# One program block, a reordered chain ahead of the expert loop, and a tail on TensorE and ScalarE

**Profile.** The page is one execution under the profiler, slowest core; times in us unless marked ns, Lnnn a source line. Parts: engine busy times, 40 slices in busy tenths (PEclk is TensorE's granted clock), DMA queues, the critical chain, the costliest instruction groups (busy, mean ns, idle before and its releaser), DMA issues. The chain is left out here.

```text
span 1798.9 us, 23178 instructions
## 1 busy us (share of the span) xinstructions
PE 1639.1 (91%) x8903; PEld 708.0 (39%) x8904; DVE 504.8 (28%) x1278; ACT 281.6 (16%) x554; POOL 104.5 (6%) x169
## 2 busy tenths in 40 slices
PE   4899999999998987999999999999999999999950
PEld 2467555473444443333333333333333333333310
DVE  6367435130432556211111111111101111111118
ACT  3110000241223221111111111111111111111110
POOL 6001000410301000100000000000000000000010
PEclk9889999997999996999999999999999999999985
DMA  9996878941679324979989999999999999999953
GB/s 300 387 339 236 301 281 300 279 135 67 235 275 388 114 93 188 351 278 424 422 345 365 423 423 422 423 422 423 422 423 422 423 423 422 423 422 423 422 216 127
DMA packets 125302, 593.75 MB, mean 330 GB/s; under 512 B 13737, under 2 KB 18633, under 8 KB 66201
## 3 DMA queue, kind: packets, MB, share of 16 engines
q1 hardware_dynamic: 105840, 547.95, 76.3%
q0 software_dynamic: 9136, 24.54, 4.3%
q10 hardware_dynamic: 10274, 20.53, 3.2%
HBM read 565.78 MB, written 27.16 MB: 330 GB/s over the span
## 5 line engine op out<-in xcount | busy, mean ns | idle before, releaser
L2353 PE MATMUL bank<-ring,BC 128*64 128x512 f32 x2176 | 497.2, 595 | 33.0 <-DMA ring<-in_exp_w_up 32.1
L2353 PEld LDWEIGHTS bank<-ring,BC 128*64 128x64 f32 x2176 | 178.9, 137 | 344.8 <-issue 268.0
L2370 PE MATMUL bank<-ring,BC 128*64 128x512 f32 x1088 | 241.0, 595 | 0.0
L2257 DVE TENSOR_TENSOR BC<-BC,bank 64x512 f32<-64x512 f32 x34 | 23.5, 692 | 508.3 <-ACT BC L2293 508.3
L2328 PE MATMUL bank<-H,BC 128*64 128x512 f32 x560 | 151.6, 599 | 1.9 <-DVE slot_f L2240 1.9
L2370 PEld LDWEIGHTS bank<-ring,BC 128*64 128x64 f32 x1088 | 75.1, 137 | 140.0 <-issue 135.9
L1901 PE MATMUL bank<-ring,MT 128*128 128x512 f32 x224 | 101.3, 606 | 1.0 <-issue 0.8
L1809 PE MATMUL bank<-ring,MT 128*128 128x512 f32 x192 | 85.4, 598 | 1.0 <-ACT X L713 1.0
L2293 ACT ACTIVATE BC<-bank 64x512 f32<-64x512 f32 x34 | 20.0, 589 | 401.0 <-PE bank L2353 401.0
L2328 PEld LDWEIGHTS bank<-H,BC 128*64 128x64 f32 x560 | 42.6, 136 | 90.5 <-issue 87.7
L2332 PE MATMUL bank<-H,BC 32*64 32x512 f32 x280 | 75.2, 613 | 0.0
(11 more groups left out here) (522 smaller groups left out, 1461.3 us busy)
## 6 DMA issues: line engine op xcount, KB each, us to landing
ring<-in_exp_w_gate SPq DMA_DIRECT2D x128, 1024.0 KB, 21.6
ring<-in_exp_w_up SPq DMA_DIRECT2D x128, 1024.0 KB, 23.5
ring<-in_exp_w_down SPq DMA_DIRECT2D x128, 1024.0 KB, 20.3
ring<-in_ada_w SPq DMA_DIRECT2D x96, 1024.0 KB, 7.5
ring<-in_w_in SPq DMA_DIRECT2D x20, 1024.0 KB, 9.0
y_dram<-BC ACTq DMA_DIRECT2D x68, 256.0 KB, 7.9
ring<-in_w_out SPq DMA_DIRECT2D x16, 1024.0 KB, 10.5
y_dram<-X POOLq DMA_DIRECT2D x4, 1024.0 KB, 11.5
```

The lines of the kernel that those rows point to most:

```text
L2257: V.tensor_tensor(AC[hi, :], SG[hi, :], bank[hi, 2, :], ALU.mult).then_inc(S("act_ready"), 1)
L2353: mm = pe.matmul(bank[64 * i:64 * i + 64, 2, :], xT[:, q // 2, k % 4, 64 * (q % 2):64 * (q % 2) + 64], ring[:, j, 512 * (k % 4):512 * (k % ...
L2370: mm = pe.matmul(bank[64 * (c % 2):64 * (c % 2) + 64, 4 + c // 2, :], aT[:, j, :], ring[:, 8 + j, 512 * c:512 * c + 512], start=(j == 0), ...
```

**Starting point.**

| what | us |
|---|---|
| median of 3 runs (1798.17 to 1803.77) | 1801.05 |
| the profiled execution: its own time | 1801.02 |
| its span | 1798.9 |
| TensorE busy | 1639.1 (91%) |
| VectorE busy | 504.8 (28%) |
| ScalarE busy | 281.6 (16%) |
| first expert matmul, start | 716.58 |
| TensorE waits for conditioning weights, 40 to 200 us | 4.5 |

**Reference program.**

```python
x  = layernorm(ALPHA * x + g1 * (mixed @ w_out)) * ln1_g + ln1_b
h2 = layernorm(x) * (1 + sc2) + sh2
# router: best of 4 groups, then the best 2 of its 8 experts
g_logits = h2 @ rg_w + rg_b          # softmax, top 1
e_logits = h2 @ re_w + re_b          # within the group: softmax, top 2, renormalised
comb = one_hot(group) * (g_val * within)          # [T, 32]
act = silu(h2 @ w_gate[e]) * (h2 @ w_up[e]) * comb[:, e]
f   = sum_e act @ w_down[e]                       # 32 experts, FE = 512
y   = layernorm(ALPHA * x + g2 * f) * ln2_g + ln2_b
```

**Patch.** The three blocks become one: each engine goes from its router code into the loop and the tail without a common end. The chunk order and TensorE's order in the first projections change. The sample rows' moments and h2 are computed earlier. The second prompt block's h2 is made by TensorE (a diagonal of `rho` times H plus the rank-four rest) and copied by ScalarE; VectorE keeps the first block's. The counts of tokens per expert take five wider matmuls in place of ten. The blocks that each expert needs come from one compare and one reduction. The block table, the integer slots and the expert weights `cwt` are computed after the first selection. The five matmuls on `ones` before the loop are gone; twenty come after the loop. In the tail TensorE weights and adds the two gathered results with diagonals `DW`, and ScalarE sums squares in place of `bn_stats`.

```diff
-        plan += [("adaq", j, x) for x in range(8)] + [("qkv", 3, j - 1)]
+        plan += [("adaq", j, x) for x in range(4)] + [("qkv", 3, j - 1)] + [("adaq", j, x) for x in range(4, 8)]
...
+        def moe_dve(dve, rows_done, go, end_of, first_of, behind, lg, gm, m1, m2):
+            V = nc.vector
...
+            dve.nop().then_inc(S("ys_dve"), 1)
+            select(0)
+            rows_done(2)
+            rows_done(3)
+            after = RT[0:NBLK, 0, 0, :]
+            go(V.tensor_scalar(after, end_of[0:NBLK, :], rc[0:NBLK, R_P:R_P + 1], None, ALU.is_le),
+               V.tensor_scalar(rsm[:, 6, 0, 0:2], slot_f[:, 2, :], 4.0, rc[:, R_Q:R_Q + 1], ALU.mult, ALU.add),
+               V.tensor_scalar(rsm[:, 6, 1:3, 0:2], slot_f[:, 0:2, :], float(SLOTS), None, ALU.add),
+               V.tensor_scalar(behind[0:1, 0:1], end_of[0:1, E - 1:E], float(E), None, ALU.subtract))
+            V.tensor_reduce(xf[0:NBLK, 0:1].unsqueeze(2), after.unsqueeze(1), AX.X, ALU.add).then_inc(S("xf_ready"), 1)
+            rows_out(0)
+            dve.wait_ge(S("xf_ps"), since("xf_ps") + 1)
+            go(V.tensor_scalar(xf[0:1, :], bank[0:1, 3, 0:NBLK], E - 1.0, None, ALU.min))
+            V.tensor_copy(rint[0:1, 0:1], behind[0:1, 0:1]).then_inc(S("rint_ready"), 1)
...
+            turned_out(0)
+            go(V.tensor_copy(slot_i[:, 0:2, :], rsm[:, 6, 1:3, 0:2]), V.tensor_copy(slot_i[:, 2, :], rsm[:, 6, 0, 0:2]))
+            select(1)
+            V.tensor_tensor(rsm[:, 1, :, :], lg, gm.to_broadcast([P, 3, NEG]), ALU.subtract).then_inc(S("lg_sub"), 1)
...
+            for b in range(3):
+                for i in range(2):
+                    V.tensor_scalar(DW[:, b, i, :], ident, cwt[:, b, i:i + 1], None, ALU.mult).then_inc(S("dw_ready"), 1)
...
+            pe.wait_ge(S("g2_ready"), 5)
+            pe.wait_ge(S("h2a_ready"), since("h2a_ready") + 4)
+            pe.wait_ge(S("h2_ready"), 4)
+            gather(0)
+            pe.wait_ge(S("xf_ready"), since("xf_ready") + 1)
+            pe.matmul(bank[0:1, 3, 0:NBLK], xf[0:NBLK, 0:1], ident[0:NBLK, 0:NBLK], start=True, stop=True)\
+              .then_inc(S("xf_ps"), 1)
+            turn(0)
+            pe.wait_ge(S("rint_ready"), since("rint_ready") + 3)
+            expert_loops(pe, body)
+            tail_pe(pe)
...
+        def tail_pe(pe):
+            pe.wait_ge(S("dw_ready"), 6)
+            for i in range(4 * WARM):
+                pe.matmul(bank[:, 6, :], ones, H[:, 0, 0:512], start=True, stop=True)
+            for b in F_ORDER:
+                pe.wait_ge(S(f"y_in{b}"), 32)
+                for q, at in enumerate(Y_BANKS[b]):
+                    if b == 1 and q == 3:
+                        pe.wait_ge(S("mom_read"), 1)
+                    for i in range(2):
+                        y = Y[:, b, i, 512 * q:512 * q + 512]
+                        mm = pe.matmul(bank[:, at, :], DW[:, b, i, :], y, start=(i == 0), stop=(i == 1))
+                    mm.then_inc(S("y_ps"), 1)
+                if b == 0:
+                    pe.wait_ge(S("x_sq"), 1)
+                    pe.matmul(bank[:, 7, 0:2], Q4, mq[:, 16:18], start=True, stop=True).then_inc(S("smp_mom"), 1)
...
+        def tail_act(act):
+            act.wait_ge(S("x_sum"), 1)
+            nc.scalar.activation(Yq[1], xq, ACT.Square, accum_out=mq[:, 17:18]).then_inc(S("x_sq"), 1)
...
+            for b in range(2):
+                for q in range(4):
+                    c = slice(512 * q, 512 * q + 512)
+                    act.wait_ge(S("x_sum"), 2 + 4 * b + q)
+                    nc.scalar.activation(Y[:, b, 1, c], X[:, b, c], ACT.Square, accum_out=S2[:, b, 1, q:q + 1])\
+                      .then_inc(S("x_sq"), 1)
+                act.wait_ge(S("ln_var"), LN_DONE["ln2"] + 2 + b)
+                nc.scalar.activation(M2[:, b, 4:5], M2[:, b, 3:4], ACT.Sqrt).then_inc(S("ln_std"), 1)
...
+            def add(n, y, at, gain, x, total):
+
+                dve.wait_ge(S("y_ps"), n)
+                go(V.tensor_tensor(y, bank[:, at, :], gain, ALU.mult))
+                V.scalar_tensor_tensor(out=x, in0=x, scalar=ALPHA, in1=y, op0=ALU.mult, op1=ALU.add, accum_out=total)\
+                 .then_inc(S("x_sum"), 1)
+
+            def block(b):
+
+                for q in range(4):
+                    c = slice(512 * q, 512 * q + 512)
+                    add(Y_FROM[b] + q + 1, Y[:, b, 0, c], Y_BANKS[b][q], G2[:, c], X[:, b, c], S2[:, b, 0, q:q + 1])
+                m = M2[:, b, :]
+                dve.wait_ge(S("x_sq"), 5 + 4 * b)
+                go(V.tensor_reduce(m[:, 0:2].unsqueeze(2), S2[:, b, :, :], AX.X, ALU.add))
...
+            add(1, Yq[0], 7, G2s, xq, mq[:, 16:17])
+            dve.wait_ge(S("smp_mom"), 1)
...
+            block(0)
+            block(1)
...
+                nc.scalar.mul(DR, ident, rho[:, 1:2]).then_inc(S("dr_ready"), 1)
+                for i in range(4):
+                    act.wait_ge(S("h2a_ps"), since("h2a_ps") + i + 1)
+                    nc.scalar.copy(H[:, 1, 512 * i:512 * i + 512], bank[:, 4 + i, :]).then_inc(S("h2a_ready"), 1)
...
+                last_block(7, 1, lambda: moments(6, 2, 2))
...
+                dve.wait_ge(S("ms_root"), since("ms_root") + 2)
+                go(V.reciprocal(sm[:, 10:11], sm[:, 11:12]),
+                   V.scalar_tensor_tensor(out=hs_q, in0=xs, scalar=sm[:, 6:7], in1=Ss, op0=ALU.subtract, op1=ALU.mult))
+                V.scalar_tensor_tensor(out=hs_q, in0=hs_q, scalar=sm[:, 10:11], in1=Shs, op0=ALU.mult, op1=ALU.add)\
+                 .then_inc(S("hs_ready"), 1)
...
-                for i in range(8):
-                    b, q = i // 4, i % 4
-                    z = H[:, b, 512 * q:512 * q + 512]
-                    dve.wait_ge(S("k4_ps"), since("k4_ps") + i + 1)
-                    stt(z, z, rho[:, b:b + 1], bank[:, H2_BANKS[i], :], ALU.mult, ALU.add).then_inc(S("h2_ready"), 1)
-
+                def rows_done(q):
+
+                    z = H[:, 0, 512 * q:512 * q + 512]
+                    dve.wait_ge(S("k4_ps"), since("k4_ps") + q + 1)
+                    stt(z, z, rho[:, 0:1], bank[:, H2_BANKS[q], :], ALU.mult, ALU.add).then_inc(S("h2_ready"), 1)
+
+                rows_done(0)
+                rows_done(1)
...
+                rank = bank[:, L_BANK, 0:96].rearrange("p (b e) -> p b e", b=3)
+                count, base = bank[:, L_BANK, 96:128], RT[:, 9, :, :]
+                xe, end_of, first_of, behind = (xt[:, i, :] for i in range(4))
+                go(V.tensor_tensor(xk, spread(count, 5), spread_mid(rc[:, R_T:R_LTS], E), ALU.is_ge))
+                go(V.tensor_reduce(xe.unsqueeze(2), xk, AX.X, ALU.add))
+                go(V.tensor_tensor_scan(end_of, ones[:, 0:E], xe, 0.0, ALU.mult, ALU.add))
+                go(V.tensor_tensor(first_of, end_of, xe, ALU.subtract))
                 go(V.scalar_tensor_tensor(out=base, in0=spread_mid(first_of, 3), scalar=float(SLOTS), in1=rank,
                                           op0=ALU.mult, op1=ALU.add))
-                go(V.tensor_tensor(M1, M1, base, ALU.mult), V.tensor_tensor(M2, M2, base, ALU.mult))
-                go(V.tensor_reduce(slot_f[:, :, 0:1], M1, AX.X, ALU.add), V.tensor_reduce(slot_f[:, :, 1:2], M2, AX.X, ALU.add))
-
-                go(V.tensor_scalar(rsm[:, 6, 0, 0:2], slot_f[:, 2, :], 4.0, rc[:, R_Q:R_Q + 1], ALU.mult, ALU.add))
-                go(V.tensor_copy(slot_i[:, 0:2, :], slot_f[:, 0:2, :]),
-                   V.tensor_copy(slot_i[:, 2, :], rsm[:, 6, 0, 0:2]),
-                   V.tensor_tensor(RQ[0:1, :, :], spread_mid(end_of[0:1, :], NBLK), spread(rc[0:1, R_J:R_J + NBLK], E),
-                                   ALU.is_le))
-
-                go(V.tensor_reduce(xf[0:1, :].unsqueeze(2), RQ[0:1, :, :], AX.X, ALU.add))
-                go(V.tensor_scalar(xf[0:1, :], xf[0:1, :], E - 1.0, None, ALU.min))
-                go(V.tensor_copy(rint[0:1, 0:1], inc[0:1, E - 1:E]),
-                   V.tensor_copy(rint[0:1, I_EXPERT:I_EXPERT + NBLK], xf[0:1, :]),
-                   V.tensor_copy(rint[0:1, I_FIRST:I_FIRST + E], first_of[0:1, :]))
+                both = RT[:, 6:8, :, :]
+                go(V.tensor_tensor(both, both, spread_mid(base.rearrange("p b e -> p (b e)"), 2)
+                                   .rearrange("p i (b e) -> p i b e", b=3), ALU.mult))
+                go(V.tensor_reduce(slot_f[:, :, :].rearrange("p b i -> p i b").unsqueeze(3), both, AX.X, ALU.add))
+                moe_dve(dve, rows_done, go, end_of, first_of, behind, lg, gm, m1, m2)
...
+                mod_turned(0)
                 for i in range(4):
                     ada_quarter(1, 0, i)
-                mod_turned(0)
+                pe.wait_ge(S("bct_ready"), 4)
+                u_part(0, 0)
...
+                pe.wait_ge(S("dr_ready"), since("dr_ready") + 1)
+                for q in range(4):
+                    pe.matmul(bank[:, 4 + q, :], DR, H[:, 1, 512 * q:512 * q + 512], start=True, stop=False)
+                    rest(1, q, 4 + q, False).then_inc(S("h2a_ps"), 1)
```

(188 more changed lines are left out.)

490 lines of the change are left out of this document (169 added, 321 removed).

**Effect.** New time over old: 0.9957, so close to no change.

The changed kernel took 1792.7 us in the median, against 1801.05 us before; the ratio of the times is 0.9957, with a 95% interval of 0.9941 to 0.9973. That is 8 us, or 0.4%, faster, where 15 us had been forecast. Six runs lay between 1787.27 and 1795.94 us (their median is 1792.5); a seventh took 2859.49 us at a mean granted clock of 0.555, was disturbed and is left out of the ratio.

What follows compares the result with a forecast made beforehand. The prediction took chains, not data, to bound the kernel where the change acts, chiefly VectorE's before the loop. 1801 - 11 (earlier loop start) - 2 (first projections) - 2 (tail) gave 1786 us, range 1778 to 1795.

Steps and rivals of the forecast that it cites:

- its terms (1.3 + 1 + 6): Between logits and loop: expert weights off the chain 1.3 us, ranks copy and stepped compare 1 us, earlier selection 6 us.
- four full matmuls more: TensorE ahead of the counts: four added matmuls, 1.7 us each at half clock, let eat 4 us of the shorter chain's gain.
- the order of the slots: After the slots: selection no longer waits behind block table and end of block, which come later or beside TensorE's gather; 6 us.
- ahead of the logits: Before the last router logits: the samples' moments and h2 move into a 5.4 us wait of VectorE; 4 us counted.
- the first projections: First projections: the new order may fill part of TensorE's 4.5 us of waits for weights; 2 us.
- The tail: After the expert loop: blocks of 13.6 us in place of 15.6, mostly offset by waiting samples; with missing block end, 2 us.
- terms that add up to 13.2: Each tail block: four steps of about 1.5 us, 2 us of moments and 5.2 us of normalisation, stated as 13.6.
- The way to slower: Without five warming matmuls, TensorE at half clock doubles counts, first gather, first expert and last products: 1808 us; slower 0.02.

**Why the prediction was right in its direction and too large in size.**

- **The main cause.** TensorE's h2 for the second prompt block ate the shorter chain. Four matmuls of a diagonal (128 rows) with H, each followed by a rest (the rank-four part of h2, a matmul of 32 rows), kept TensorE busy without a gap from 678.9 to 694.9 us, ahead of the expert counts. With the first block's rests behind it, the counts waited 12 us for it (684.46 to 696.58). The forecast had VectorE's chain as the limit of this stretch; it was TensorE's queue. With that h2 put back on VectorE and the rest of the change kept (but for one rest that moves behind the counts), the kernel took 1780.5 us instead of 1792.7, and the stretch from the last logits to the first expert matmul fell from 34.3 to 23.4 us. Before the change it was 34.0 us, so the rest of the change is worth 10.6 us there, where its terms (1.3 + 1 + 6) came to 8.3.
- **The step that failed.** The forecast counted "four full matmuls more", 1.7 us each at half clock, and let them eat 4 us, against 2.8 us that VectorE was to save by them: 1.2 us net. Net they cost 10.9 us. Each diagonal took 2.08 us, and the rest behind it another 2.07, though it has only 32 rows. The forecast had no term for where the rests stand. Before the change, those of different row groups stood together and ran on top of one another: nine of their instructions took 3.76 us, at half clock too. Running the four diagonals first and the four rests after them shortened the stretch to 28.7 us and the time to 1785.7. The Trainium skill, "TensorE: Matmul & The Clock Gate", section "Why this matters for your kernels", says that a single matmul of 32 rows takes as long as one of 128, and that the gain lies in running several at once. By that rule the interleaved rests had to cost as much as the diagonals, and the trace agrees: 2.07 beside 2.08 us.
- **The clock.** It was at 0.50 from 666 to 702.7 us, so this work cost nearly twice what it would at full clock (2.08 us a diagonal against 1.13). With seven matmuls on constants in TensorE's gaps before it, the clock held at 1.0 until 690 us, and the same work left a stretch of 26.4 us and a time of 1784.0. The forecast saw the half clock (0.50 from 680 to 700 us in the kernel before), but not that TensorE's queue would become the limit, which is when the clock has a price.
- **Right: the order of the slots.** Block table and end of block left the path as foreseen, from 5.9 to 0.15 us between slots and selection. The gain showed only where TensorE's queue was shorter. With the counts alone moved forward, the slots stood 10 us earlier, but the gather began only 2.1 us sooner. That kernel took 1788.1 us; another 2.1 us of its gain lie in the loop, where the clock did not fall at the first expert.
- **Right, a bit large: ahead of the logits.** 4 us were forecast for the samples' earlier moments, and the stretch lost 3.1 us.
- **Unresolved: the first projections.** 2 us were forecast; 0.5 us were gained up to the last projection in the profiled pair. TensorE's waits for the conditioning weights fell from 4.5 to 1.6 us, beside a new wait of 2.3 us for VectorE. Runs of the same code reached the point after these projections at 170.9 to 174.1 us, so this pair can't settle it.
- **The tail: 2 us forecast, 4.0 measured.** The missing block end brings the first gather 2.3 us closer to the last expert matmul (8.6 to 6.3 us), as forecast (2), and it does so with the tail of before too (6.3). The rest was forecast as nearly nothing and gave 1.7: VectorE's blocks start 9.0 us later after the first gather (22.6 for 13.6 us), since the samples wait for TensorE behind the first block's products, but they take 10.7 us less from start to end (25.0 for 35.7). Of this, 5.9 us are the samples' normalisation, which stood between the blocks and now stands ahead of them. One of its operations had taken 5.08 us beside an addition on GpSimd and takes 0.75 now; the forecast had no such term. A block takes 12.5 us, where 15.6 stood before and 13.6 had been forecast (from terms that add up to 13.2). With the tail of before put back, the stretch took 58.9 us, between 61.0 and 57.1.
- **Also on the path: the twenty matmuls in the tail.** The profile's chain goes through them (1734.28 to 1751.70), and only then do the samples' products start. With the tail of before, the samples' data were used 4.9 us after the first gather and the first block's 11.8 us after it; here that would be 1745.1 and 1752.1. The first block's products follow those of the samples at about 1753.4, so I estimate some 1.3 us lost at this clock. No run tried fewer.
- **The way to slower** (a clock at half for the counts, the gather, the first expert and the last products, 1808 us) held only for h2 and the counts, which ran at half clock before as well. The first gather ran at full clock (1.94 us for eight instructions, as before), the first expert's 64 instructions took 15.65 us in both kernels, and in the tail, with the twenty added matmuls, the clock stayed at 1.0 (1735 to 1770 us), where it was at 0.50 from 1745 us before.

Of the 15 us forecast, 7 were to come between logits and loop, and none did (+0.3); ahead of the logits 3.6 came of 6, in the loop 0.6 of none, in the tail 4.0 of 2. That the time lay within the stated range (1778 to 1795 us) is partly luck: its largest part, the stretch between logits and loop, gave nothing, and the tail gave 2 us more than forecast.

**What to carry to other kernels.**

Work moved to an engine with a low busy share costs nothing only if it does not stand in that engine's queue ahead of what the next engine waits for; price it by its place in the queue, at the clock that the stretch shows. Matmuls of few rows are cheap in a run of different row groups and dear when each stands between two full ones (at full clock 0.33 and 1.12 us here). Where TensorE's queue is the limit at half clock, matmuls on constants in the gaps before it are worth a try: seven of them gained 9 us here. Look too at whether such matmuls stand in the queue ahead of something whose data are already there.

**What was not expected of the hardware.**

The clock stayed at 0.50 through 24 us in which the profile shows no gap of TensorE (678.9 to 702.8; the ends of matmuls are modelled in it), as long as diagonals of 128 rows and rests of 32 alternated and small matmuls followed. With the four diagonals one after another, it rose while they ran (0.63 in 682 to 686, then 1.00). The Trainium skill, "TensorE: Matmul & The Clock Gate", section "What's actually happening", says that activity releases the throttle. The run with the diagonals first agrees; the changed kernel differs, busy throughout by the profile and at half clock all the while, and the measurement decides. Why the clock stayed low in the alternating order is open: no run shows the cause.

The clock also fell again soon after such stretches. The first eight gather instructions took 3.6 us in the run with seven matmuls in the gaps and 3.7 in that with the four diagonals ahead of the four rests, against 1.94 in the changed kernel. TensorE had stood idle for 3.54 and 3.55 us just before them, and for 1.73 us in the changed kernel. Both kernels were faster all the same.
